# Gated delta rule, input stage: the v tiles' silu ahead of copies, turns inside the next product, scalars under the third product, last tile in two parts

### What does this kernel compute?

```python
z = h @ p['w_in']
qa, ka, va, ga, aa, qkv_b, beta_b, a_b, gb, u_c = split_cols(z, IN_SIZES)
...
xp = jnp.concatenate([conv_buf.astype(qkv_b.dtype), qkv_b], axis=1)
conv = xp[:, 0:T] * p['conv_w'][0]
for j in range(1, CONV_W):                      # CONV_W = 4
    conv = conv + xp[:, j:j + T] * p['conv_w'][j]
conv_buf_new = xp[:, T:]
qb, kb, vb = split_cols(jax.nn.silu(conv), (GDN_QK, GDN_QK, GDN_V))
qb = l2norm(qb.reshape(B, T, GDN_HEADS, GDN_DK)) * GDN_DK ** -0.5
kb = l2norm(kb.reshape(B, T, GDN_HEADS, GDN_DK))
vb = vb.reshape(B, T, GDN_HEADS, GDN_DV)
beta = jax.nn.sigmoid(beta_b.astype(f32))
log_g = -jnp.exp(p['gdn_a_log'].astype(f32)) * jax.nn.softplus(a_b.astype(f32) + p['gdn_dt_bias'].astype(f32))
o_b, s_gdn_new = gdn_recurrence(qb, kb, vb, beta, log_g, s_gdn)
```

### Which lines change?

On ScalarE the silu of tiles 8 and 9 stands ahead of the copies of the next tile. The copy of `narrow` columns, the root, the sigmoid, the exponentials and the logarithm stand between the copies of tile 10. On TensorE the nine turns of a tile are split: two groups stand after the second piece of the next tile's product, the third group after its last piece; the turns of `narrow` go to another bank and stand after the first piece of tile 10. On VectorE the small operations on beta and gates stand ahead of the convolution of tile 10, and the last tile is convolved in two parts, columns 0 to 727 and 728 to the end (`CUT = PIECES[2][0]`), each with its own silu.

```diff
@@ -1602,6 +1602,7 @@
         block = ctx.enter_context(nc.Block())
         w_in = rows_view(d["w_in"][0])
         V0 = 2 * HEADS
+        CUT = PIECES[2][0]
 
 
         PAIRED = range(2, V0)
@@ -1714,12 +1715,12 @@
 
         @block.tensor
         def _(pe):
-            def turn_v(j):
-
-                pe.wait_ge(silu_done, 2 * (j + 1))
+            def turn_v(j, groups):
+
+                pe.wait_ge(silu_done, 2 * (j + 1) if j < NCV - 1 or groups[-1] else 2 * j + 1)
                 if j == V0:
                     pe.wait_ge(pads, 4)
-                for q in range(3):
+                for q in groups:
                     n = 3 * (j - V0) + q
                     if n >= 2:
                         pe.wait_ge(v_done, n - 1)
@@ -1750,9 +1751,8 @@
             def turn_narrow():
                 pe.wait_ge(narrow_out, 3)
                 pe.wait_ge(folds, 2)
-                pe.wait_ge(v_done, 3 * (NCV - 2 - V0))
                 for i in range(NT):
-                    last = nc.tensor.matmul(ps[4][:, NARROW * i:NARROW * i + NARROW], narrow_cols[:, P * i:P * i + P], fold[:],
+                    last = nc.tensor.matmul(narrow_ps[1][:, NARROW * i:NARROW * i + NARROW], narrow_cols[:, P * i:P * i + P], fold[:],
                                             start=i == 0, stop=i == NT - 1, skip_group_check=True)
                 last.then_inc(narrow_turned, 1)
 
@@ -1767,6 +1767,10 @@
                     for k in range(KD):
                         last = nc.tensor.matmul(ps[n][:, 0:width], g.cv_w(j % 2)[:, k], g.h[:, k, at:at + width], start=k == 0, stop=k == KD - 1)
                     last.then_inc(psum, 1)
+                    if n == 0 and j == 10:
+                        turn_narrow()
+                    if n and j > V0:
+                        turn_v(j - 1, (0, 1) if n == 1 else (2,))
 
             def pair_products(group, r):
                 R = 2 * (group - 1) + r
@@ -1805,15 +1809,10 @@
                 if j == 9:
                     lengths((6, 7))
                     rates()
-                if j == NCV - 1:
-                    turn_narrow()
-                if j > V0:
-                    if j == NCV - 1:
-                        pe.wait_ge(narrow_done, 1)
-                    turn_v(j - 1)
+            turn_v(NCV - 1, (0,))
             pe.wait_ge(tails_done, NCV)
             nc.tensor.transpose(narrow_ps[0][0:TAILS, 0:P], tails[:].rearrange("p w t k -> p (w t k)"), g.ident[:]).then_inc(tails_turned, 1)
-            turn_v(NCV - 1)
+            turn_v(NCV - 1, (1, 2))
 
         @block.scalar
         def _(act):
@@ -1836,13 +1835,18 @@
                     act.wait_ge(conv, CW * (j - 2))
                     act.wait_ge(tails_done, j - 2)
 
+            def copy_piece(j, n):
+                at, width = PIECES[n]
+                act.wait_ge(psum, 3 * plain(j) + n + 1)
+                end = min(at + width, SEQ)
+                nc.scalar.activation(raw[:, j % 3, CW - 1 + at:CW - 1 + end], ps[n][:, 0:end - at], ACT.Copy).then_inc(raw_done, 1)
+                if n == 2:
+                    nc.scalar.activation(raw[:, j % 3, S0:RAW], ps[2][:, width - DEC:width], ACT.Copy).then_inc(raw_done, 1)
+
             def copies(j):
                 free(j)
-                for n, (at, width) in enumerate(PIECES):
-                    act.wait_ge(psum, 3 * plain(j) + n + 1)
-                    end = min(at + width, SEQ)
-                    nc.scalar.activation(raw[:, j % 3, CW - 1 + at:CW - 1 + end], ps[n][:, 0:end - at], ACT.Copy).then_inc(raw_done, 1)
-                nc.scalar.activation(raw[:, j % 3, S0:RAW], ps[2][:, width - DEC:width], ACT.Copy).then_inc(raw_done, 1)
+                for n in range(3):
+                    copy_piece(j, n)
 
             def first(R):
                 act.wait_ge(m.prod, 7 * R + 1)
@@ -1871,20 +1875,19 @@
             silu(V0 - 2)
             copies(V0)
             silu(V0 - 1)
-            for j in range(V0 + 1, NCV):
-                copies(j)
-                if j == 10:
-                    for n, (at, width) in enumerate(PIECES):
-                        act.wait_ge(narrow_psum, n + 1)
-                        nc.scalar.activation(narrow_cols[:, at:at + width], narrow_ps[n][0:TRIO, 0:width], ACT.Copy).then_inc(narrow_out, 1)
-                silu(j - 1)
-            silu(NCV - 1)
-            act.wait_ge(tails_turned, 1)
-            nc.scalar.activation(tail_rows, narrow_ps[0][0:TAILS, 0:P], ACT.Copy).then_inc(tail_rows_done, 1)
-            act.wait_ge(rate_loaded, 32)
+            silu(V0)
+            copies(V0 + 1)
+            silu(V0 + 1)
+            for n, (at, width) in enumerate(PIECES):
+                act.wait_ge(narrow_psum, n + 1)
+                nc.scalar.activation(narrow_cols[:, at:at + width], narrow_ps[n][0:TRIO, 0:width], ACT.Copy).then_inc(narrow_out, 1)
+            free(V0 + 2)
+            copy_piece(V0 + 2, 0)
             act.wait_ge(narrow_done, 1)
             nc.scalar.activation(unit[:], narrow[:, :, 0:2 * HEADS], ACT.Sqrt, bias=g.eps[:]).then_inc(root_done, 1)
             nc.scalar.activation(g.gdn_beta[:], narrow[:, :, 2 * HEADS:3 * HEADS], ACT.Sigmoid).then_inc(beta_done, 1)
+            copy_piece(V0 + 2, 1)
+            act.wait_ge(rate_loaded, 32)
             nc.scalar.activation(rate[:], rate[:], ACT.Exp).then_inc(rate_done, 1)
             act.wait_ge(step, 1)
             nc.scalar.activation(soft[:], g.gdn_log_g[:], ACT.Abs).then_inc(soft_done, 1)
@@ -1892,11 +1895,26 @@
             nc.scalar.activation(soft[:], soft[:], ACT.Exp, scale=-1.0).then_inc(soft_done, 1)
             act.wait_ge(soft_done, 2)
             nc.scalar.activation(soft[:], soft[:], ACT.Ln, bias=1.0).then_inc(soft_done, 1)
+            copy_piece(V0 + 2, 2)
+            silu(V0 + 2)
+            last = NCV - 1
+            free(last)
+            copy_piece(last, 0)
+            copy_piece(last, 1)
+            act.wait_ge(conv, CW * (last + 1))
+            act.wait_ge(v_turned, 3 * (last - 1 - V0))
+            nc.scalar.activation(v_cols[:, last % 2, 0:CUT], acc[:, 0:CUT], ACT.Silu).then_inc(silu_done, 1)
+            copy_piece(last, 2)
+            act.wait_ge(conv, CW * (last + 2))
+            nc.scalar.activation(v_cols[:, last % 2, CUT:SEQ], acc[:, CUT:SEQ], ACT.Silu)
+            nc.scalar.activation(v_cols[:, last % 2, SEQ:TOK], acc[:, SEQ + CW - 1:RUN], ACT.Silu).then_inc(silu_done, 1)
+            act.wait_ge(tails_turned, 1)
+            nc.scalar.activation(tail_rows, narrow_ps[0][0:TAILS, 0:P], ACT.Copy).then_inc(tail_rows_done, 1)
 
         @block.vector
         def _(dve):
-            def out_v(j):
-                for q in range(3):
+            def out_v(j, groups):
+                for q in groups:
                     n = 3 * (j - V0) + q
                     dve.wait_ge(v_turned, n + 1)
                     h = j - V0
@@ -1912,10 +1930,14 @@
                 dve.wait_ge(pads, 2)
                 if j:
                     dve.wait_ge(silu_done, 2 * j)
-                nc.vector.tensor_scalar(acc[:], raw[:, j % 3, 0:RUN], taps[:, j, 0:1], None, ALU.mult).then_inc(conv, 1)
+                convolve_columns(j, 0, RUN, CW * j)
+
+            def convolve_columns(j, a, b, before):
+                nc.vector.tensor_scalar(acc[:, a:b], raw[:, j % 3, a:b], taps[:, j, 0:1], None, ALU.mult).then_inc(conv, 1)
                 for t in range(1, CW):
-                    dve.wait_ge(conv, CW * j + t)
-                    nc.vector.scalar_tensor_tensor(acc[:], raw[:, j % 3, t:t + RUN], taps[:, j, t:t + 1], acc[:], ALU.mult, ALU.add).then_inc(conv, 1)
+                    dve.wait_ge(conv, before + t)
+                    nc.vector.scalar_tensor_tensor(acc[:, a:b], raw[:, j % 3, a + t:b + t], taps[:, j, t:t + 1], acc[:, a:b],
+                                                   ALU.mult, ALU.add).then_inc(conv, 1)
 
             def add(to, a, b, of_a=None):
                 for at, of in to:
@@ -1965,20 +1987,18 @@
                 next(sums)
             convolve(V0 - 2)
             convolve(V0 - 1)
-            for j in range(V0, NCV):
-                convolve(j)
-                if j == NCV - 1:
-                    dve.wait_ge(narrow_turned, 1)
-                    nc.vector.tensor_copy(narrow[:], ps[4][:, 0:NT * NARROW].rearrange("p (i c) -> p i c", i=NT)).then_inc(narrow_done, 1)
-                if j > V0:
-                    out_v(j - 1)
-            out_v(NCV - 1)
+            convolve(V0)
+            out_v(V0, range(3))
+            convolve(V0 + 1)
+            dve.wait_ge(narrow_turned, 1)
+            nc.vector.tensor_copy(narrow[:], narrow_ps[1][:, 0:NT * NARROW].rearrange("p (i c) -> p i c", i=NT)).then_inc(narrow_done, 1)
             dve.wait_ge(narrow_done, 1)
             dve.wait_ge(rate_loaded, 32)
             nc.vector.tensor_tensor(g.gdn_log_g[:], narrow[:, :, 3 * HEADS:], dt_bias[:].unsqueeze(1).broadcast_to([P, NT, HEADS]),
                                     ALU.add).then_inc(step, 1)
```

(14 more changed lines are left out.)

### What does the profiler show before the change?

One profiled execution on the slowest core, in us unless ns is written; L12 is line 12 of the kernel. 1 busy time (PEld: TensorE's weight loads), 2 busy tenths in 40 slices (PEclk: granted clock), 3 DMA queues, 4 the chain that ended last, 5 costly groups with the idle time before them and its releaser, 6 DMA issues. The chain is left out here.

```text
span 1960.8 us, 26486 instructions
## 1 busy us (share of the span) xinstructions
PE 1793.2 (91%) x10747; PEld 1111.0 (57%) x10747; DVE 836.8 (43%) x1511; ACT 425.6 (22%) x823; POOL 157.5 (8%) x222
## 2 busy tenths in 40 slices
PE   6999989999998999999869999899999959999990
PEld 4575565664445688677447777668844433333330
DVE  3928401302107433455334554443355653444447
ACT  4221021004104111122121222301102212333332
POOL 2000000000000000111011111000000001222210
PEclk8999989999999999999879999999999959999995
DMA  9076551011003110111010000121250187888317
GB/s 319 33 102 193 210 165 43 1 49 43 0 27 56 33 33 11 34 33 24 20 23 2 13 13 13 39 55 33 97 176 33 43 282 241 293 290 298 114 76 283
DMA packets 143682, 188.58 MB, mean 96 GB/s; under 512 B 20913, under 2 KB 117801, under 8 KB 140377
## 3 DMA queue, kind: packets, MB, share of 16 engines
q1 hardware_dynamic: 129210, 155.70, 25.8%
q0 software_dynamic: 8112, 28.04, 4.0%
q10 hardware_dynamic: 6240, 3.15, 0.7%
HBM read 158.32 MB, written 27.37 MB: 95 GB/s over the span
## 5 line engine op out<-in xcount | busy, mean ns | idle before, releaser
L3274 PE MATMUL ex_ps<-ex_ring,ex_xt 128*64 x400 | 179.2, 601 | 4.1 <-DVE ex_xt L3503 4.1
L3276 PE MATMUL ex_ps<-ex_lane_in,ex_xt 128*64 128x512 f32 x400 | 179.2, 601 | 0.0
L3274 PEld LDWEIGHTS ex_ps<-ex_ring,ex_xt 128*64 128x64 f32 x400 | 55.3, 139 | 120.5 <-issue 120.5
L460 PE MATMUL fr_ps<-h,fr_w_gate 128*128 128x364 f32 (+1 forms) x384 | 120.1, 471 | 1.6 <-DMA fr_w_gate<-in_w_gate 1.6
L460 PEld LDWEIGHTS fr_ps<-h,fr_w_gate 128*128 128x128 f32 x384 | 72.0, 190 | 50.6 <-issue 7.3
L1768 PE MATMUL cv_ps<-h,late 128*128 128x364 f32 (+1 forms) x288 | 92.0, 482 | 3.0 <-PEq L3595 3.0
L3295 PE MATMUL ex_ps<-ex_ring,ex_inner_t 128*64 x200 | 91.2, 598 | 2.5 <-ACT ex_lane_down L3347 1.9
L3297 PE MATMUL ex_ps<-ex_lane_down,ex_inner_t 128*64 128x512 f32 x200 | 91.2, 598 | 0.0
L1768 PEld LDWEIGHTS cv_ps<-h,late 128*128 128x128 f32 x288 | 56.2, 196 | 37.9 <-issue 7.2
L3530 DVE COPY ex_inner_t<-ex_ps 128x256 f32<-128x256 f32 x25 | 10.6, 424 | 145.9 <-PE ex_ps L3285 145.9
L2346 PE MATMUL gd_ps<-h,out_w 128*128 128x364 f32 (+1 forms) x192 | 70.0, 498 | 2.5 <-DMA out_w<-in_w_in 2.5
(11 more groups left out here) (659 smaller groups left out, 3302.1 us busy)
## 6 DMA issues: line engine op xcount, KB each, us to landing
fr_y_cols<-in_w_ada SPq DMA_DIRECT2D x8, 2048.0 KB, 7.7
ex_ring<-in_w_exp_gate SPq DMA_DIRECT2D x16, 1024.0 KB, 8.1
ex_ring<-in_w_exp_up SPq DMA_DIRECT2D x16, 1024.0 KB, 11.7
ex_ring<-in_w_exp_down SPq DMA_DIRECT2D x16, 1024.0 KB, 13.1
ex_ring<-ys_dram SPq DMA_DIRECT2D x8, 1024.0 KB, 11.9
mix<-in_x_prompt SPq DMA_DIRECT2D x8, 512.0 KB, 10.4
glu_w_br<-in_w_ada SPq DMA_DIRECT2D x4, 1024.0 KB, 13.6
branch<-in_w_in SPq DMA_DIRECT2D x2, 2048.0 KB, 14.6
```

Source lines behind the costliest of these rows:

```text
L460: last = nc.tensor.matmul(ps[n][:, 0:width], w_gate[:, j % 2, k], g.h[:, k, at:at + width], start=k == 0, stop=k == KD - 1)
L3274: nc.tensor.matmul(gu_ps[s % 2][A], xt[:, s % 2, k, A], ring_part(place, 2 * FF * k, 2 * FF), start=k == 0, stop=k == KD - 1, skip_group_c ...
L3276: last = nc.tensor.matmul(gu_ps[s % 2][B], xt[:, s % 2, k, B], lane_in[:, s % 2, k], start=k == 0, stop=k == KD - 1, skip_group_check=True)
```

### What were the times without the change?

| what | value |
|---|---|
| time, median of 3 runs | 1961.08 us (1959.97 to 1963.36) |
| the profiled execution, its own time | 1962.67 us, span 1960.8 us |
| PE busy over the span | 1793.2 us (91%) |
| first matmul of tile 8's product | at 914.49 us |
| last operation of the stage (VectorE, L1993) | 1010.24 us + 0.20 us |
| first transfer of the next stage (L2093) | at 1010.68 us |
| convolution of a tile, VectorE | 0.79 us (L1915) + 4.14 us (three of L1918) |
| silu of a tile, ScalarE | 1.06 us (L1825) + 0.26 us (L1826) |
| one group out of PSUM, VectorE (L1903) | 0.56 us |
| load of a ScalarE function table | 1.28 us |

### What did the forecast say?

The order of the queues bounds the stage: product 11 ends near 988.5 us instead of 993.3, plus 9.5 us behind it, so the stage ends near 998 us, 12.4 us earlier; predicted 1948.7 us, likely 1945.5 to 1953.

### What happened to the run time?

The edit saved 0.84% of the run time.

| | before | after |
|---|---|---|
| median time | 1961.28 us (1959.97 to 1963.36, 4 runs) | 1943.22 us (1939.09 to 1950.02, 4 runs) |
| the profiled execution, its own time | 1962.67 us, span 1960.8 us | 1950.02 us, span 1948.3 us |
| ratio | | 0.9916, 95% interval 0.9898 to 0.9933 |
| first matmul of tile 8's product (A) | 914.49 us | 916.41 us |
| first transfer of the next stage (B) | 1010.68 us | 994.12 us |

The kernel is 18.1 us faster by the medians (13 to 20 us by the interval), and the stretch that the change rewrites is 18.5 us shorter in the traces. The profiled execution after was the slowest of its four: it lost 1.9 us ahead of the stretch and 4.1 us behind it (950.1 us from B to the end before, 954.2 after), where both kernels have the same instructions.

The account below looks back on a forecast made before the run.

Parts of the forecast that it names:

- 6.8 us of waits and 1.7 us of low clock: Ahead of product 11 on TensorE: waits for silu (2.78 us) and VectorE (4.02 us), and the low clock, are taken away.
- the first step that failed: Ahead of product 11's end: 2.1 us of small turns and about 1.6 us of tile 10's turns added; end near 988.5 us.
- the second step that failed: Behind the last product: copies, turns, second convolution part (3.5 us), silu (1.1), last copy and hand-overs (0.8) sum to 9.5 us.
- no engine is full: Where the change acts, no engine is full; the order of the queues bounds the stage.
- everything behind the last product as serial: After the last product: small columns' turns, convolution, 5.11 us wait, 18 turns and about 5.5 us of scalars follow serially.
- they fit under the pieces of tile 10: Scalars, with about 6 us of table loads and small operations, fit under the second and third pieces of tile 10.
- the gain passes through whole: The next stage starts behind a barrier and depends on nothing older, so the 12.4 us should pass through whole.
- way to a slower end: TensorE waits at several pieces for an unfinished convolution, some 7 us on each of three tiles: about 1970 us; slower 0.02.

### Why the gain was larger than predicted

The kernel became 18.1 us faster (1961.28 to 1943.22 us), and the forecast said 12.4 us (1948.7 us, range 1945.5 to 1953). The mechanism was as forecast: TensorE's waits between two products go, and the clock comes back with them. But two steps of its sum were mis-sized, both on the side of too little gain, and the measured time lies below the range. By the forecast's sum the stretch from tile 8's first matmul to the first transfer of the next stage would have taken about 83.7 us; it took 77.71, so 6.0 us are to be explained, 2.95 ahead of the last product's end and 3.1 behind it.

The main cause of the gain is the order of the v tiles' work. With silu ahead of the copies, and each tile's PSUM banks emptied before VectorE convolves the next tile, TensorE no longer waits between the products of tiles 10 and 11. With the scalars back at the end of the stage and the last tile in one part, so that of the change only this order and the place of the small columns' turns were left, the stretch took 85.61 us instead of 96.19, and the whole 9.9 us less. Of these 10.6 us, 7.8 lie ahead of the last product's end, and 2.8 behind it, where the last convolution and the scalars start earlier. Putting the order back for tiles 8 and 9 in the changed kernel lengthened the stretch by 11.1 us. The scalars under the third product and the split last tile make up the other 7.9 us; taken back one at a time they cost 5.2 and 3.7 us. Those two add up to 1.0 us more than the 7.9, since the first scalars at the end run beside the last tile's turns: from the tail rows' copy to the next stage the scalars take 7.35 us in either case, but the turns and their copies alone take 2.2 us there with the tile split and 3.2 with the tile whole.

**Waits and clock ahead of the last product.** The forecast took away 6.8 us of waits and 1.7 us of low clock. Both are gone in the trace: TensorE is busy for all of the 9 us in which it was busy for 2.44, and the granted clock there is 1.00 instead of 0.61. With the order put back the waits were 3.14 and 4.02 us, and the first two pieces of the next product took 11.87 us instead of 9.95. The Trainium skill (TensorE: Matmul & The Clock Gate, Part 1) says that the clock has two states and that recent activity of the array opens the gate to the full one; the traces agree, with 0.61 in the mean beside the waits and 1.00 without them. The clock was a follower of the waits here: with the turns outside the products, but without the waits, it stayed at 1.00.

**What was put ahead of the last product's end: the first step that failed.** The forecast added 2.1 us of small turns and about 1.6 us of tile 10's turns, and kept those of tiles 8 and 9 at their old price. The small turns cost what was said (2.08 us). The nine turns of tile 9 had taken 2.24 us between the two products, at the low clock (9.04 us between the products, less 6.8 us of waits). Inside the next product they cost 0.86 us: 17.73 us from start to start of tiles 10 and 11, less 14.79 for a product and 2.08 for the small turns. The forecast took the low clock out of the product behind these turns, but left it in the turns. Six turns of tile 10 cost 0.67 us (15.46 less 14.79); the 1.6 us put for them is about what nine turns of tile 8, with a wait of 0.32 us, had taken in the kernel before (951.38 to 952.96 us). And tile 8's were 0.6 us cheaper. These 1.4, 0.9 and 0.6 us make up the 2.95 us by which the last product ended earlier than forecast, 71.06 us into the stretch instead of 74.0.

Most of tile 9's 1.4 us is the clock and not the place of the turns. With all turns outside the products, and the clock at 1.00, the nine turns of tile 9 cost 1.08 us and a wait of 0.32 us (18.27 us from start to start, less 14.79 and 2.08). Standing inside the product takes away that wait and 0.2 us more. In that kernel the last product ended 71.47 us into the stretch; tile 10's turns, put at 1.6 us in the forecast, all stand behind it there.

**The tail: the second step that failed.** The forecast counted 9.5 us behind the last product, 9.7 with the hand-over to the next stage; it took 6.65 us. The second part of the convolution was put at 3.5 us, "two thirds of a whole one", but the cut is at column 728 of 1091, so that one third is left: it took 2.29 us and its silu 0.6 instead of 1.1. With the cut moved to 384, which does leave two thirds, the part took 3.55 us and the stretch grew by 1.58 us. The remaining 1.4 us are the hand-overs, put at 0.8 us and the next stage's 0.24 where the trace has 0.4 in all, the turns with their last copy (2.0 us instead of 2.3), and the work ahead of the second part (1.4 instead of 1.8).

**Two readings of the kernel before that did not enter the sum.** The forecast began by saying that no engine is full. In the trace TensorE was busy for 71.70 of the 78.83 us up to the last product's end; the 7.1 us of idle time there are the two waits and 0.32 us at tile 8's turns. It also read everything behind the last product as serial. But TensorE's wait of 5.11 us ran beside the last convolution, and the turns of the small columns beside silu of tile 10, so these are not terms to be added; the whole tail was 17.4 us.

**The scalars.** The forecast that they fit under the pieces of tile 10 held: the last one ended at 970.77 us, 0.9 us before the turns that follow the third piece. At the end of the stage they cost 5.2 us; four table loads of 1.28 us stand one behind another in their chain. The Trainium skill (ScalarE: Activation LUTs, What ACT_TABLE_LOAD costs) states 1283 ns for a load, and the trace agrees. The same section of the Trainium skill adds a drain of about 1380 ns to each switch. Here, in the kernel with the scalars at the end, a load began 0.02 us after the function before it had ended (990.68 to 990.70), and the next function 0.02 us after the load (991.98 to 992.00), so the measured switch is about 1.3 us, and it is the measured one that counts here.

**The next stage.** The forecast that the gain passes through whole held as far as the runs can tell: 18.5 us in the stretch, and 18.1 us in the medians with an interval of 13 to 20 us. The forecast's way to a slower end, waits at several pieces for a convolution that is not done, did not occur: silu of each tile was done before its first turn, by 1.3 us for tile 8 (939.30 us), the closest, and by 2.6 us for tile 10 (978.89 us).

### What carries over to other kernels?

Where the queues of several engines each work in program order, look at which engine does next-tile work before it frees what the current tile's consumer waits for. Here one such inversion on ScalarE and one on VectorE cost TensorE 2.78 and 4.02 us of waits at a single place. Undoing both took 10.6 us off the stretch, 7.8 us ahead of the last product's end and 2.8 us behind it; no run undid one without the other. When a wait is taken away, price the work around it anew as well, since it stood at the low clock: nine turns of 2.24 us became 1.08 us at the full clock, and 0.86 us inside a product. Count from the code how much of a split piece is left behind the last arrival; one third for two thirds was 1.6 us of an 18 us gain. What is left now behind the last product is 6.65 us; ahead of it TensorE is busy all the time, so no wait is left there to take away.

### What was not expected of the hardware?

The same instructions behind the stretch took between 947.0 and 954.2 us in eight profiled executions of eight kernels; what makes them differ is not shown. So a part of 5 us doesn't show in medians of four runs, while the stretch in one trace does show it: the same work up to the end of the last product took 71.05 or 71.06 us in five traces. Cutting the last convolution in two cost VectorE 5.9 us (3.62 and 2.29) for the 4.95 us of one whole, about 0.24 us for each of the four more operations; it paid because only the second part stands behind the last copy.
